# Reordering three places in the second block's mixers of a fused two-block kernel

**Trace summary.** How to read it: one execution, slowest core, us unless ns; L and a number is a source line. 1 busy time by engine, 2 the same in 40 slices (tenths; PEclk the granted TensorE clock), 3 DMA queues, 4 the chain that set the end, 5 groups by cost and what they waited for, 6 DMA issues and landing times.

```text
span 1006.1 us, 12310 instructions
## 1 busy us (share of the span) xinstructions
PE 949.8 (94%) x5044; PEld 550.6 (55%) x5044; DVE 449.8 (45%) x973; ACT 242.2 (24%) x472; POOL 40.8 (4%) x39
## 2 busy tenths in 40 slices
PE   6999989989999999979997999999998999999995
PEld 6845667554333333339996866666766333333332
DVE  4545577362223222247495767835266122222224
ACT  2421335020000000025455355432242010000002
POOL 1013220000000000000000000000000000000000
PEclk9999999989999999999999999999997999999998
DMA  9442220668999999984652233344487899999993
GB/s 366 167 167 84 84 84 1 251 267 345 431 427 426 428 427 427 425 346 142 259 206 107 84 126 126 126 161 170 171 353 301 367 427 427 427 427 429 427 429 145
DMA packets 21071, 276.45 MB, mean 275 GB/s; under 512 B 2448, under 2 KB 2704, under 8 KB 3856
## 3 DMA queue, kind: packets, MB, share of 16 engines
q1 hardware_dynamic: 20720, 273.54, 66.7%
q10 hardware_dynamic: 288, 2.02, 0.5%
HBM read 274.51 MB, written 1.05 MB: 274 GB/s over the span
## 4 chain that ended last, share of the span: by engine, by line
PE 82%; DMA 7%; DVE 7%; ACT 2%; issue 1%; POOL 0%; POOLq 0%; SPq 0%; DVEq 0%; ACTq 0%
PE bank L1145 20%; PE bank L1161 10%; PE bank L628 6%; PE bank L1336 6%; PE bank L668 4%; PE bank L669 4%; PE bank L670 4%; PE bank L643 3%; DMA weight_ring<-in_w_dn 3%; DMA more_slots<-in_w_dn 3%; PE bank L1116 2%; PE bank L1002 2%; PE bank L1181 2%; PE bank L703 2%; PE bank L705 2%; PE bank L704 2%
## 5 line engine op out<-in xcount | busy, mean ns | idle before, releaser
L1145 PE MATMUL bank<-more_slots,experts 128*64 128x512 f32 x592 | 134.3, 597 | 0.7 <-DMA more_slots<-in_w_gu 0.7
L1898 DVE TENSOR_TENSOR weight_rest<-weight_ring,w_hi 128x1024 fp32r<-128x1024 f32 (+1 forms) x72 | 83.9, 1193 | 64.7 <-ACT w_hi L1729 64.4
L1145 PE MATMUL bank<-weight_ring,experts 128*64 128x512 f32 x432 | 98.6, 598 | 0.5 <-DVE experts L1898 0.5
L1729 ACT ACTIVATE w_hi<-weight_ring 128x1024 fp32r<-128x1024 f32 (+1 forms) x72 | 71.7, 1033 | 51.5 <-DMA weight_ring<-in_w_in 21.3
L1683 ACT ACTIVATE yg_hi<-bank 128x512 fp32r<-128x512 f32 x32 | 18.8, 595 | 265.6 <-PE bank L1161 265.6
L1898 DVE TENSOR_TENSOR resid<-resid,bank 128x512 f32<-128x512 f32 x72 | 48.5, 682 | 76.2 <-PE bank L1182 67.4
L1898 DVE TENSOR_TENSOR experts<-bank,consts 128x512 f32<-128x512 f32 x40 | 27.3, 690 | 121.8 <-PE bank L1118 118.8
L1145 PEld LDWEIGHTS bank<-more_slots,experts 128*64 128x64 f32 x592 | 40.1, 137 | 74.0 <-issue 72.3
L668 PE MATMUL bank<-w_hi,x_lo 128*128 128x512 f32 (+1 forms) x176 | 70.7, 401 | 2.4 <-ACT mixers L1820 1.7
L669 PE MATMUL bank<-w_hi,x_hi 128*128 128x512 f32 (+1 forms) x176 | 68.6, 390 | 0.0
L670 PE MATMUL bank<-weight_rest,x_hi 128*128 128x512 f32 (+1 forms) x176 | 67.9, 386 | 0.0
(11 more groups left out here) (311 smaller groups left out, 1380.0 us busy)
## 6 DMA issues: line engine op xcount, KB each, us to landing
more_slots<-in_w_gu SPq DMA_DIRECT2D x37, 2048.0 KB, 18.2
weight_ring<-in_w_gu SPq DMA_DIRECT2D x27, 2048.0 KB, 16.8
more_slots<-in_w_dn SPq DMA_DIRECT2D x17, 2048.0 KB, 19.7
weight_ring<-in_w_dn SPq DMA_DIRECT2D x15, 2048.0 KB, 22.3
weight_ring<-in_w_mg SPq DMA_DIRECT2D x8, 2048.0 KB, 8.1
weight_ring<-in_w_in SPq DMA_DIRECT2D x6, 2048.0 KB, 9.1
weight_ring<-in_w_in_a SPq DMA_DIRECT2D x5, 2048.0 KB, 7.6
weight_ring<-in_w_out SPq DMA_DIRECT2D x4, 2048.0 KB, 7.7
```

The source lines that it names most:

```text
L1145: t = e.matmul(f.ap[H64[y], :], xg[:, 4 * h + d, 64 * y:64 * y + 64], w[:, y, d, :], start=h == 0 and d == 0, stop=h == 1 and d == 3)
L1729: e.activation(hi, src, ACT.Copy).then_inc(split_hi.sem, split_hi.give((name, c)))
L1898: return e.tensor_tensor(o, a, b, op)
```

**Timings so far.**

| | before |
|---|---|
| median of 3 runs | 1008.35 us (1007.18 to 1010.15) |
| the profiled execution | 1008.03 us |
| its span, first to last instruction | 1006.1 us |
| mean granted TensorE clock, share of full | 0.982 |
| PE busy | 949.8 us (94%) |
| DVE busy | 449.8 us (45%) |
| ACT busy | 242.2 us (24%) |
| chain that ended last, by engine | PE 82%, DMA 7%, DVE 7%, ACT 2% |

**Reference program.**

```python
def hybrid_mixer(h, ...):
    proj = h @ w_in
    u, v, gate_b, rec_b, q, kv, nsa_g, xd, mg = jnp.split(proj, cuts, axis=-1)
    y_a = gmlp_mixer(u, v, ...)
    y_b = rglru_mixer(gate_b, rec_b, ...)    # gates: sigmoid(xc @ lru_wa + ba), sigmoid(xc @ lru_wx + bx)
    y_c = nsa_mixer(q, kv, nsa_g, ...)       # softmax over 15 compressed keys, and two sparse branches
    y_d = pool_mixer(xd, pool_w, pool_scale) # mixed * pool_scale
    ys = jnp.stack([y_a, y_b, y_c, y_d])
    branch = jnp.einsum('nbsc,ncd->bsnd', ys, w_branch)
    gates = jax.nn.sigmoid(mg.reshape(B, S, N_BRANCH, D_MODEL))
    merged = jnp.sum(gates * branch, axis=2)
    return merged @ w_out
```

**Modification.** Four moves, all within the second mixers. On ACT, the tanh of the first two lru products comes ahead of `sparse_exp(1)`; that of the other two stays behind it. On DVE, `split("u", 2)` and the reading of the pooling products come ahead of `compress_shift(1)`, which now stands behind `split("u", 3)`, and `compress_scale(1)` stands one operation further back. On PE, the last turning of `merged` (with its wait for the last branch product's reader) stands behind chunk 0 of out0_2 and no longer ahead of it; out0_2 so claims its two banks ahead of the turning's two. No operation is added or taken out.

```diff
-            def split_tokens(name, keys, x_of=None):
+            def split_tokens(name, keys, x_of=None, between=None):
+
                 fills = [claim(key) for key in keys]
                 for c in range(4):
+                    if c == 1 and between:
+                        between()
                     wh, wl = split_chunk(name, c)
...
-            e.wait_ge(bank[("br", 15)].free, bank[("br", 15)].turn)
-            turn_rows("mergedT", merged, KD, 4)
-            split_tokens("out0_2", [("out0_2", i) for i in range(NT)], "mergedT")
+
+            def turn_last():
+                e.wait_ge(bank[("br", 15)].free, bank[("br", 15)].turn)
+                turn_rows("mergedT", merged, KD, 4)
+
+            split_tokens("out0_2", [("out0_2", i) for i in range(NT)], "mergedT", turn_last)
...
             split("v", 3)
-            sparse_exp(1)
-            for c2 in range(0, 4, 2):
+
+            def lru_gates(c2):
                 for name, dst, hb in (("lru_wa", la, 0), ("lru_wx", ti, 4)):
                     f = read(bank[(name, c2)])
                     for c in (c2, c2 + 1):
                         t = e.activation(dst[:, c, :], f.ap[:, (c - c2) * S:(c - c2 + 1) * S], ACT.Tanh,
                                          bias=half_b2[:, hb + c:hb + c + 1], scale=0.5)
                     t.then_inc(f.free, 1)
+
+            lru_gates(0)
+            sparse_exp(1)
+            lru_gates(2)
             split("u", 0)
...
             split("u", 0)
             compress_scale(0)
-            split("u", 1)
-            compress_shift(1)
-            split("u", 2)
+            split("u", 1, 2)
             for c2 in range(2):
                 f = read(bank[("pool", c2)])
                 for c in (2 * c2, 2 * c2 + 1):
                     t = ts(y_d[:, c, :], f.ap[:, (c % 2) * S:(c % 2 + 1) * S], PP("pool_scale", c, c + 1), ALU.mult)
                 t.then_inc(f.free, 1)
             split("u", 3)
-            compress_scale(1)
+            compress_shift(1)
             e.wait_ge(ma2.sem, ma2.at("th"))
             step(ts(tmp4, th_, -1.0, ALU.mult, 1.0, ALU.add))
+            compress_scale(1)
             step(e.reciprocal(tmp4, tmp4))
```

**Estimate beforehand.** PE was taken to bound the stage, its idle time being what can be won. Waits of 3.8 + 1.7 + 1.5 us plus 3.2 us of clock gave 10.2 us, less 0.7 us for loads: 9.5 us, so 998.8 us, range 996.5 to 1003.5.

**After the run.** The edit saved 1.0% of the run time.

| | before, same chip | after |
|---|---|---|
| median | 1009.25 us (4 runs) | 999.33 us (998.07 to 1000.43, 4 runs) |
| ratio | | 0.9896, 95% interval 0.9877 to 0.9916 |
| the profiled execution / its span | 1008.03 / 1006.1 us | 998.37 / 996.5 us |
| mean granted TensorE clock | 0.982 | 0.987 |
| PE busy | 949.8 us (94%) | 944.9 us (95%) |

A forecast was written before the change was run, and what follows sets the result against it.

The forecast's parts named there:

- Ahead of u, 3.8 us: Start of u: reading the pooling products ahead of the second shift on DVE removes PE's 3.8 us wait.
- some 2 us later against u's start: Second shift and scale on DVE: some 2 us later, but PE wants them only about 5.6 us into u.
- Ahead of v, 1.7 us: Start of v: two banks of gates read before the exponential are free in time; PE's 1.7 us wait goes.
- At the last turning, 1.5 us: End of the mixers: chunk 0 of out0_2, 12 products in 2.8 us, covers PE's 1.5 us wait.
- The clock, 3.2 us: Heads of v and u: without standstills TensorE's clock holds instead of falling to 0.50, saving 1.55 + 1.65 us.
- The 0.7 us taken off for the experts' weight loads: Experts after the mixers: loads run at nearly the full rate, so 0.7 us of the gain is deducted.
- The way to the other side: Middle of u: late second compression pass stalls PE about 3.8 us, 1.6 us slower clock; 1013.8 us; slower chance 0.02.

**Why the prediction was right.**

The prediction was 998.8 us within 996.5 to 1003.5 us; 999.33 us was measured against 1009.25, a ratio of 0.9896 (0.9877 to 0.9916). The gain forecast was 9.5 us; the medians differ by 9.9 us, and the two traces by 10.7 us in the part that was changed and behind it: 7.5 us of waits and 3.0 us of slower clock, and 0.2 us at the end.

The main cause is that three standstills of PE, which bounds this stage, went away, since the reader that frees a PSUM bank, or the work behind a wait, was put ahead of something that had to wait anyway; and that TensorE's clock no longer fell behind the longest. The largest part is the reading of the pooling products on DVE: with it alone (and the second compression pass put behind it) the kernel took 1002.75 us against 1010.34, a ratio of 0.9925 (0.9905 to 0.9945), and its trace shows 4.06 us less between v and u and 1.46 us less in u. (Ratios here are estimates over the runs, not quotients of the medians.)

**Ahead of u, 3.8 us were expected and came (4.05 us by the two traces).** DVE works through its list in order; its read of the two banks that u needs stood behind a shift that waited for PE's own turning. After the change DVE had read them 0.8 us before PE came to u. The second compression pass was expected some 2 us later against u's start; its end came 1.0 us later (2.0 us behind u's start before, 3.0 us after), which cost nothing.

**Ahead of v, 1.7 us were expected and came (1.78 us by the two traces).** ACT now reads the two banks that v needs ahead of the exponential, which waits for DVE anyway. With the two gates alone read ahead of the exponential the kernel took 1006.06 us against 1010.34 (ratio 0.9969, 0.9948 to 0.9991). The following wait, ahead of u, stayed at 3.8 us and swallowed nothing. In the trace after, the exponential still waited 0.33 us for DVE when the gates had been read.

**At the last turning, 1.5 us were expected and came, with 0.2 us more.** With the first chunk of out0_2 put ahead of the turning, and nothing else, the kernel took 1008.54 us against 1010.34 (ratio 0.9982, 0.9968 to 0.9997), and the stretch from u to the last projection was 1.68 us shorter, exactly as in the trace of the whole change. Twelve products of 0.23 us cover the wait of 1.5 us for the last reader.

**The clock, 3.2 us were expected, 1.55 at v and 1.65 at u; the pair of traces shows 3.0 us, but the half at v is not a fixed saving.** At u the granted clock was at the lower level, 1.2 GHz (0.50 to 0.54 of full), in all three traces in which the 3.8 us wait stands unfilled (before, with the ACT move alone, with the PE move alone), and u took 13.80 to 13.87 us against 12.35 us after. With that wait left as long as it was, but filled with products that nobody reads, the clock stayed at 1.00 and u took 12.34 us; this shows the standstill as the cause. At v the trace before had 0.50 for 3.1 us and v took 12.7 us, but with the DVE moves alone, and with the PE move alone, the same wait of 1.7 us stood there with the clock at 1.00 behind it, and v took 11.2 us. The prediction took one trace's low clock for what every execution pays. In the average over runs the term at v is worth between 0 and 1.5 us; how often the clock falls there was not measured, nor why it fell in one trace and not in the two others. With nothing for it the same sum would have given about 1000.4 us, still inside the range. The Trainium skill, "TensorE: Matmul & The Clock Gate", section "HAM oscillation — how this bites in real kernels", says that a long enough wait between bursts of products, there for DMA, throws TensorE back to its lower clock. The three low readings at u and the filled run agree; at v one and the same wait of 1.7 us left the lower clock in one trace and the full clock in two.

**The 0.7 us taken off for the experts' weight loads were not lost.** I expected the loads, near the full rate, to eat part of the gain. From the last projection to the end it was 255.09 us after and 255.27 before, and PE's waits for loads there are 1.6 us in both. The loads wait for the products that free their slots (one of them for DVE), and so move with them: the first three are issued 7.75 us sooner (the first at 729.57 us, not 737.32), the next 9.42 us sooner (741.60, not 751.02), by as much as out1_2 starts sooner (741.41, not 750.83).

**The way to the other side did not come.** It had the second compression pass, moved back on DVE, come too late for its turning in the middle of u. The scale ended at 550.5 us and PE came to the turning at 553.2 us, 2.7 us later.

The sum of the parts holds: 5.5 + 3.2 + 1.7 = 10.4 us by the traces of the single moves, against 10.7 us in the trace of the whole. The three moves work in different stretches, and none of them changes what the others wait for: with the DVE moves alone the waits of 1.7 and 1.5 us stand as before, with the ACT move alone those of 3.8 and 1.5 us, with the PE move alone those of 3.8 and 1.7 us. The times are too coarse for this: the ratios of the single moves give 7.6, 3.1 and 1.8 us, 12.5 in all against 10.5, with 1.5 to 2.2 us of uncertainty on each.

The mechanism held at each step but for the clock at v. That the forecast came within about half a microsecond of the time is in part luck: the clock at v was counted in full for every run, and the 0.7 us for the loads did not come, and these two errors go opposite ways.

**What to carry to other kernels.**

A PSUM ring couples engines through the order of their lists: look for the claim at which PE stands, name the reader that frees that bank, and see what stands ahead of it in its list. If that is an operation that itself waits for PE, the reader can pass it at no cost, as long as what it passes has slack of its own. The Trainium skill, "Perfetto Trace Analysis", section "Matmuls", asks that products rotate through banks so that reading one overlaps the next group; here six banks did, and PE still stood for 3.8 us, because the right reader came too late in its list.

A standstill of PE is to be counted with the slower products behind it, but only with the part that recurs: look at the same place in more than one trace before the clock goes into a sum.

**What the runs showed of the hardware.**

The granted clock behind one and the same standstill can differ between executions: 1.7 us of it, behind 1.1 us of products with only 15 columns, left 0.50 in one trace and 1.00 in two; 3.8 us left 0.50 to 0.54 in three of three; 1.5 us ahead of the last turning, behind full products, left 1.00 in the trace before.

A plain f32 product of 512 columns stands in the trace as two instructions 0.43 us apart, while the products of the fp32r splits, also 512 columns, follow one another every 0.23 us. At the lower level these were 0.43 us apart (533.90 and 534.33 us in the trace before).
